# Head 0's query by itself in the first tile, latent weights in paired chunks, and two more early chunks of the input projection

## The edit

Early chunks: EARLY has chunk 5 of tile 1's wide product and chunk 0 of its latents besides the five of before. Chunk 5 is loaded in two halves into conv_acc and kfull, the latents' chunk into a free part of the arena. Paired chunks: the latents' weights come as four chunks of 256 rows in every tile (two products a chunk), not as eight of 128. The expert query of tile 0's heads 0 to 3 comes in three parts: head 0 (peer_a, 256 columns, four chunks of 256 rows), head 1 (peer_b, likewise), heads 2 and 3 (peer_01 as before). Each part has its own copy, transposes, scores and save. The numbers at which constants are loaded move with the fewer chunks.

```diff
+PAIRED = {"latent", "peer_a", "peer_b"}
+def chunks_of(which):
+    return KT // 2 if which in PAIRED else KT
...
-         + gemm("peer_00", 0, 4) + [("turn", "expert_gain"), ("peer_row",)] + gemm("peer_00", 4) + [("quarter_copy", 0)] + gemm("peer_01", 0, 1)
-         + [("turn", "peer_00"), ("keep", "peer_00")] + gemm("peer_01", 1, 2) + [("quarter_scores", 0), ("quarter_save", 0)]
-         + gemm("peer_01", 2) + [("quarter_copy", 1), ("turn", "peer_01"), ("keep", "peer_01"), ("quarter_scores", 1),
-                               ("quarter_save", 1)]
+         + gemm("peer_a", 0, 3) + [("turn", "expert_gain"), ("peer_row",)] + gemm("peer_a", 3) + [("early_copy", 0)]
+         + gemm("peer_b", 0, 2) + [("turn", "peer_a"), ("keep", "peer_a")] + gemm("peer_b", 2, 3)
+         + [("early_scores", 0), ("early_save", 0)] + gemm("peer_b", 3) + [("early_copy", 1)] + gemm("peer_01", 0, 2)
+         + [("turn", "peer_b"), ("keep", "peer_b")] + gemm("peer_01", 2, 3) + [("early_scores", 1), ("early_save", 1)]
+         + gemm("peer_01", 3) + [("early_copy", 2), ("turn", "peer_01"), ("keep", "peer_01"), ("early_scores", 2),
+                                 ("early_save", 2)]
          + gemm("peer_1") + choice(0, 1) + choice(1, 1) + [("expert_input",), ("peer_copy", 1), ("turn", "peer_1"), ("keep", "peer_1"),
                                             ("sub_scores", 1)])
...
-                  *chunks("latent", 3, 3, 4, 4, 5, 5, 6, 6),
+                  *chunks("latent", 3, 4, 5, 6),
...
-EARLY = [(1, "project", k) for k in range(5)]
+EARLY = [(1, "latent", 0)] + [(1, "project", k) for k in range(6)]
...
+        early_latent = region(3680, 2 * LATENT)
...
+        def early_parts(which, k, src):
+            if which == "latent":
+                return [(early_latent.rearrange("p (a c) -> p a c", a=2), src.rearrange("(a p) c -> p a c", p=P))]
+            if k == 5:
+                return [(early_half(k, b), src[:, b * 512:(b + 1) * 512]) for b in range(2)]
+            return [(early_home(k), src if k < 3 else src.rearrange("p (h c) -> p h c", h=4))]
...
+                if which in PAIRED:
+                    sp.dma_start(wring[:, place(n), 0:2 * cols].rearrange("p (a c) -> p a c", a=2),
+                                 dram[name][2 * k * P:2 * (k + 1) * P, col:col + cols]
+                                 .rearrange("(a p) c -> p a c", p=P)).then_inc(w_landed[place(n)], 16)
...
+            def early_copy(t, part):
+                act.wait_ge(*expert_row(t))
+                act.wait_ge(*used_all(t, ("peer_a", "peer_b", "peer_01")[part]))
+                at = (0, 256, 512)[part]
+                cols = (256, 256, 512)[part]
+                act.activation(row_b[:, at:at + cols], g[:, part, 0:cols], ACT.Copy, scale=rinv[:, 3:4]) \
+                   .then_inc(pq_saved if part == 2 else pq_early, 1)
...
+            def early_save(t, part):
+                act.wait_ge(sub_ready, part + 1)
+                at, many = ((0, 2), (2, 2), (4, 4))[part]
+                act.activation(scores[:, at:at + many, :], early_bank(part).rearrange("p (s n) -> p s n", n=KEYS),
+                               ACT.Copy).then_inc(sub_saved, 1)
```

More of the change, by code:

```diff
@@ L42 @@
            "mem_out": ("w_mem_out", 0, 1024), "peer_0": ("w_peer_query", 0, 1024),
-           "peer_00": ("w_peer_query", 0, 512), "peer_01": ("w_peer_query", 512, 512),
+           "peer_a": ("w_peer_query", 0, 256), "peer_b": ("w_peer_query", 256, 256), "peer_01": ("w_peer_query", 512, 512),
            "peer_1": ("w_peer_query", 1024, 1024)}
 TURNS = {"latents": 1, "conv": 1, "q": 2, "k": 2, "attention": 1, "mem_input": 2, "mem_query": 2,
-         "mem_probs": 2, "mem_output": 2, "peer_input": 2, "peer_0": 2, "peer_1": 2, "peer_00": 1, "peer_01": 1, "memory_keys": 4, "expert_gain": 2,
+         "mem_probs": 2, "mem_output": 2, "peer_input": 2, "peer_0": 2, "peer_1": 2, "peer_a": 1, "peer_b": 1, "peer_01": 1, "memory_keys": 4, "expert_gain": 2,
          "final_gain": 2, "x": 2}
@@ L60, in pairs, with gemm @@
     return [divmod(i, TAPS) for i in range(batch * TAP_BATCH, (batch + 1) * TAP_BATCH)]
-def gemm(which, first=0, end=KT):
-    return [("times", which, k) for k in range(first, end)]
+PAIRED = {"latent", "peer_a", "peer_b"}
+def chunks_of(which):
+    return KT // 2 if which in PAIRED else KT
+def gemm(which, first=0, end=None):
+    return [("times", which, k) for k in range(first, chunks_of(which) if end is None else end)]
 def choice(first, many=2):
@@ L255 @@
 BANK_NUMBER, BANK_AT, BANK_AFTER = bank_order()
-SECOND_BANK = {"latent": "x", "mem_query": "mem_input", "mem_out": "mem_output", "peer_0": "peer_input", "peer_00": "peer_input"}
+SECOND_BANK = {"latent": "x", "mem_query": "mem_input", "mem_out": "mem_output", "peer_0": "peer_input", "peer_a": "peer_input"}
 GAINS = [(t, args[0]) for t, name, *args in PROGRAM if name == "gain"]
@@ L467, in build @@
         pq_saved = sem("peer_query_saved")
-        pq_quarter = sem("peer_query_quarter_saved")
+        pq_early = sem("peer_query_of_first_heads_saved")
         sub_ready = sem("sub_scores_ready")
@@ L522, in early_half @@
         def early_half(k, b):
+            if k == 5:
+                return (conv_acc[:, :, :].rearrange("p c t -> p (c t)"),
+                        kfull[:, :, :].rearrange("p h d -> p (h d)")[:, 0:512])[b]
             return early_home(k)[:, b * 512:(b + 1) * 512] if k < 3 else early_home(k)[:, 2 * b:2 * b + 2, :]
@@ L526, in chunk_landed, with scores_number, early_bank @@
             return w_landed[place(n)], 16 * (n // WRING + 1)
+        def scores_number(t, banks):
+            return of_tile(t, 4, banks) + (1 if t or banks > 1 else 0)
+        def early_bank(part):
+            return g[:, 3, :] if part == 2 else g[:, part, 256:512]
         def gain_number(t, what):
@@ L531, in used_all @@
         def used_all(t, which):
-            return w_used, CHUNK_NUMBER[t, which, KT - 1] + 1
+            return w_used, CHUNK_NUMBER[t, which, chunks_of(which) - 1] + 1
         def bank_filled(t, what, n=0):
@@ L600, in weights @@
                     sp.wait_ge(w_used, n - WRING + 1)
-                sp.dma_start(wring[:, place(n), 0:cols], dram[name][k * P:(k + 1) * P, col:col + cols]) \
-                  .then_inc(w_landed[place(n)], 16)
+                if which in PAIRED:
+                    sp.dma_start(wring[:, place(n), 0:2 * cols].rearrange("p (a c) -> p a c", a=2),
+                                 dram[name][2 * k * P:2 * (k + 1) * P, col:col + cols]
+                                 .rearrange("(a p) c -> p a c", p=P)).then_inc(w_landed[place(n)], 16)
+                else:
+                    sp.dma_start(wring[:, place(n), 0:cols], dram[name][k * P:(k + 1) * P, col:col + cols]) \
+                      .then_inc(w_landed[place(n)], 16)
             def inputs(t):
@@ L612, in _ @@
             sp.dma_start(tb[:, :, :], dram["xT"]).then_inc(x_landed, 16)
-            inputs_at = {chunks_before(t, ("mem_add",) if t else ("quarter_copy", 1)) + WRING: t + 1
+            inputs_at = {chunks_before(t, ("mem_add",) if t else ("early_copy", 2)) + WRING: t + 1
                          for t in range(TILES - 1)}
             for n in range(len(CHUNKS)):
-                if n == 2:
+                if n == 1:
                     inputs(0)
@@ L622, in _ @@
                         (latent_g[:, Q_RANK:], dram["kv_latent_g"].to_broadcast([P, KV_RANK]))])
+                if n == KT:
+                    constants("memory_t", [(memkv_gT[:, :], dram["memkv_gT"]), (memn_t, dram["memT"])])
                 if n == KT + 4:
-                    constants("memory_t", [(memkv_gT[:, :], dram["memkv_gT"]), (memn_t, dram["memT"])])
-                if n == 2 * KT:
                     constants("mask", [(mask[:, :], dram["mask"][LAST * P:, :])])
@@ L630, in _ @@
                         (conv_wT[:, :, :], dram["conv_wT"]), (conv_p[:, :, :], dram["conv_p"])])
-                if n == 2 * KT + 4:
+                if n == 2 * KT:
                     constants("memory", [
@@ L634, in _ @@
                         (mem_row, dram["mem"].rearrange("(m p) d -> p m d", p=P))])
-                if n == 5 * KT:
+                if n == 5 * KT - 4:
                     constants("experts", [
@@ L642, in _ @@
                         name, col, cols = WEIGHTS[which]
-                        src = dram[name][k * P:(k + 1) * P, col:col + cols]
-                        sp.dma_start(early_home(k), src if k < 3 else src.rearrange("p (h c) -> p h c", h=4)) \
-                          .then_inc(early_landed, 16)
+                        blocks = 2 if which in PAIRED else 1
+                        src = dram[name][k * blocks * P:(k + 1) * blocks * P, col:col + cols]
+                        for home, part in early_parts(which, k, src):
+                            sp.dma_start(home, part).then_inc(early_landed, 16)
                 if n in inputs_at:
@@ L796, in keep @@
```

(79 more changed lines are left out.)

## The computation

```python
def hybrid_mixer(xn, w_in, ...):
    proj = xn @ w_in                    # 1024 x 1440: 256 query latents, 128 kv latents, 32 rope, 2*512 conv
    c_q, c_kv, k_r, conv_in = jnp.split(proj, IN_SPLITS, axis=-1)
    ...                                  # attention of 8 heads on the latents, gated convolution of 31 taps
    return jnp.concatenate([attn, u], axis=-1) @ w_mix_out

def peer_channel_mixer(hn, w_peer_query, peer_sub_keys, peer_u, peer_v):
    q = (hn @ w_peer_query).reshape(B, S, PEER_HEADS, 2, PEER_HALF_DIM)     # 1024 x 2048
    sub_scores = jnp.einsum('bshpd,hpnd->bshpn', q, peer_sub_keys)
    top_s, top_i = lax.top_k(sub_scores, PEER_TOPK)                         # 16 of 128, twice a head
    cand_s = top_s[..., 0, :, None] + top_s[..., 1, None, :]
    ...
    best_s, best_pos = lax.top_k(cand_s, PEER_TOPK)                         # 16 of 256
    expert_idx = jnp.take_along_axis(cand_i, best_pos, axis=-1)
    gates = jax.nn.softmax(best_s, axis=-1)
    ...
        u = peer_u[ib]                                                      # 128 rows of 1024 for a token
        a = jax.nn.gelu(jnp.einsum('thkd,td->thk', u, xb), approximate=False)
        w = (a.astype(jnp.float32) * gb).astype(xb.dtype)
        v = peer_v[ib]
        return jnp.einsum('thk,thkd->td', w, v)

def reference(...):
    h = h + hybrid_mixer(rms_norm(h, norm_mix_g), ...)
    h = h + memory_cross_attention(rms_norm(h, norm_mem_g), mem, ...)
    h = h + peer_channel_mixer(rms_norm(h, norm_ffn_g), ...)
    return rms_norm(h, final_norm_g)
```

## Where the time went without the edit

| what | before |
|---|---|
| median of 3 runs | 1733.69 us (1732.42 to 1735.53) |
| the profiled execution: its time, its span | 1734.66 us, 1732.9 us |
| TensorE busy | 1301.4 us (75%) |
| VectorE busy | 1276.2 us (74%) |
| GpSimd busy | 1035.3 us (60%) |
| ScalarE busy | 679.2 us (39%) |
| bytes by DMA, mean rate | 663.62 MB, 383 GB/s |
| share of DMA in the chain that ended last | 39% |

### One profiled run, no edit

The page is one execution under the profiler, slowest core; times in us unless marked ns, Lnnn a source line. Parts: engine busy times, 40 slices in busy tenths (PEclk is TensorE's granted clock), DMA queues, the critical chain, the costliest instruction groups (busy, mean ns, idle before and its releaser), DMA issues.

```text
span 1732.9 us, 14732 instructions
## 1 busy us (share of the span) xinstructions
PE 1301.4 (75%) x3836; PEld 638.2 (37%) x3836; DVE 1276.2 (74%) x2688; ACT 679.2 (39%) x1923; POOL 1035.3 (60%) x1031
## 2 busy tenths in 40 slices
PE   7999788977777677978777678987778755555655
PEld 3445335633433334643333333653333311111111
DVE  1912789887757878978755878979665998988776
ACT  1322438652422336953422244964413232122112
POOL 0000467776655657776655657777566677777773
PEclk9999999989989899998999888998998987687678
DMA  9366999999999999999999999999999999999996
GB/s 328 121 222 212 344 409 409 409 409 409 409 409 409 405 389 409 409 407 409 410 409 409 409 369 409 408 392 409 409 409 409 409 402 409 409 409 409 409 409 275
DMA packets 188740, 663.62 MB, mean 383 GB/s; under 512 B 22385, under 2 KB 27889, under 8 KB 188401
## 3 DMA queue, kind: packets, MB, share of 16 engines
q0 software_dynamic: 147456, 536.94, 78.0%
q1 hardware_dynamic: 40624, 123.91, 19.1%
q10 hardware_dynamic: 576, 1.84, 0.3%
HBM read 660.50 MB, written 2.10 MB: 382 GB/s over the span
## 4 chain that ended last, share of the span: by engine, by line
DMA 39%; PE 22%; POOL 12%; DVE 11%; issue 8%; ACT 7%; SPq 0%; DVEq 0%; ACTq 0%; POOLq 0%
DMA ring<-in_peer_v,idx 30%; POOL ring L673 12%; PE acc L1611 7%; DMA ring<-in_peer_u,idx 7%; PE g L1423 4%; DVE ring L1277 4%; ACT arena L808 2%; DVE y L1294 2%; PE g L1414 2%; DMA wring<-in_w_in 2%; PE acc L1414 2%; PE tp L1352 1%; PE g L1407 1%; PE g L1403 1%; PE tp L1547 1%
## 5 line engine op out<-in xcount | busy, mean ns | idle before, releaser
L1611 PE MATMUL acc<-ring,diag 128*128 128x512 f32 x1024 | 614.2, 731 | 339.0 <-DMA ring<-in_peer_v,idx 314.8
L673 POOL DMA_INDIRECT ring<-in_peer_u,idx x512 | 509.6, 995 | 377.1 <-DVE idx L1243 195.0
L673 POOL DMA_INDIRECT ring<-in_peer_v,idx x512 | 525.2, 1026 | 298.8 <-PE acc L1611 146.3
L1277 DVE CUSTOM_DVE_ANT_0 ring<-ring,g 128x1024 f32<-128x1024 f32 x500 | 603.3, 1214 | 64.5 <-DMA ring<-in_peer_u,idx 61.6
L1611 PEld LDWEIGHTS acc<-ring,diag 128*128 128x128 f32 x1024 | 208.0, 222 | 653.9 <-issue 581.3
L1294 DVE SCALAR_TENSOR_TENSOR y<-ring,weight,y 128x1024 f32<-128x1024 f32 x196 | 251.5, 1283 | 170.9 <-DMA ring<-in_peer_v,idx 157.6
L907 ACT ACTIVATE gelu_a<-a_all 128x2 f32<-128x2 f32 x256 | 51.6, 201 | 649.5 <-DVE a_all L1277 648.6
L1423 PE MATMUL g<-wring,ta 128*128 128x512 f32 x608 | 288.0, 616 | 9.0 <-ACT ta L823 6.5
L1423 PEld LDWEIGHTS g<-wring,ta 128*128 128x128 f32 x608 | 121.1, 202 | 164.5 <-issue 149.7
L808 ACT ACTIVATE arena<-ident,conv_wT 128x128 f32<-128x128 f32 x372 | 116.7, 388 | 33.4 <-PE tp L1547 32.9
L910 ACT ACTIVATE weight<-gate,gelu_a 128x1 f32<-128x1 f32 x512 | 123.0, 287 | 8.4
(11 more groups left out here) (219 smaller groups left out, 1123.3 us busy)
## 6 DMA issues: line engine op xcount, KB each, us to landing
wring<-in_w_peer_query SPq DMA_DIRECT2D x56, 512.0 KB, 6.9
wring<-in_w_mix_out SPq DMA_DIRECT2D x32, 512.0 KB, 6.8
wring<-in_w_mem_q SPq DMA_DIRECT2D x32, 512.0 KB, 7.2
wring<-in_w_mem_out SPq DMA_DIRECT2D x32, 512.0 KB, 6.8
wring<-in_w_in SPq DMA_DIRECT2D x27, 512.0 KB, 7.5
wring<-in_w_mem_kv SPq DMA_DIRECT2D x16, 512.0 KB, 4.6
ring<-in_peer_u,idx POOLq DMA_INDIRECT x512, 12.9
ring<-in_peer_v,idx POOLq DMA_INDIRECT x512, 12.8
```

The lines of the kernel that those rows point to most:

```text
L673: pool.indirect_dma_start(ring[:, number % RING, :], None, dram[table], bass.IndirectOffsetOnAxis(ap=idx[:, t % 2, s:s + 1], axis=0)) \
L1277: dve.tensor_tensor_reduce(out=ring[:, number % RING, :], in0=ring[:, number % RING, :], in1=row_of(t) if in_sbuf else g23, scale=1.0, sca ...
L1611: ins = pe.matmul(acc[:, b * 512:(b + 1) * 512], diag[:, n % DIAGS, :], ring[:, number % RING, b * 512:(b + 1) * 512], start=beat == 0, st ...
```

## Measured

New time over old: 0.9971, so close to no change.

The changed kernel took 1728.3 us, median of 9 runs (1725.32 to 1730.79), against 1733.55 us (1731.43 to 1736.03) of the kernel before in the same runs: ratio 0.9971, 95% interval 0.9961 to 0.998. That is 5.2 us less, clear of the noise, and within the predicted range.

What follows compares the result with a forecast made beforehand. The prediction took the kernel to be bound by its DMA engines from 200 us on; 1733.7 less 2.3 us (early chunks) and 1.5 us (split) gave 1729.9 us, range 1726.3 to 1733.6.

Steps and rivals of the forecast that it cites:

- bytes brought forward out of the full stretch: From 200 us the DMA engines are full at 409 GB/s; what counts is bytes moved ahead of that.
- The early chunks, forecast 2.3 us: Near 144 us, engines almost idle: 0.95 MB of w_in comes with the early weights, worth 2.3 us at 409 GB/s.
- The memory output product: Its last chunks, queued behind the early chunks, expected just in time; slower case: delayed 2 to 3 us, ending about 1736 us.
- The larger first chunks at the start may give or take half a us: At the kernel's start: larger first weight chunks change the time by half a us either way.
- The split, forecast 1.5 us: Before 200 us: head 0 chosen about 4 us sooner; only the room of 180 to 200 us fills, about 0.6 MB, 1.5 us.
- The first gather: After head 0's choice: the split moves it from 188.43 to about 184.5 us, which isn't 4 us of the end.
- held back by head 1's choice: VectorE's rows, from 200.56 us, stand behind ScalarE's expert input and head 1's choice; the last early scores come no sooner.
- the DMA engines do not run dry: In the full stretch: waits cost only if the DMA engines run dry, which they did not in the kernel before.
- The wait for w_in in tile 1's latents: At 218.59 us: TensorE's wait, taken as 8.12 us, gets shorter but costs only if the DMA engines run dry.

## Afterwards

### Why the prediction was right, and where it missed

The main cause of the 5.2 us: from about 200 us on the kernel before is bound by its DMA engines, at 406 to 410 GB/s to 1660 us, and the change fills DMA time that was idle ahead of that. Two of its three parts do this in a way that lasts. Tile 0's weights come earlier at the start (1730.52 us with that alone against 1733.24), and 0.95 MB of tile 1's weights come forward (1730.92 us with them and the paired later latents, against 1733.69). Both together, without the split of the query, took 1728.49 us; the whole change takes 1728.3 us. Over the eight kernels that have or leave out each part, the start is worth 2.4 us, the early chunks 2.1 us and the split -0.1 us (the means of four differences each, uncertain by about 1 us).

**That bytes brought forward out of the full stretch set the gain: right.** The ledger of the two traces has the changed kernel 7.2 us of bytes ahead at 200 us and 3.8 us ahead from 260 to 1660 us, and the spans differ by 3.9 us. The Trainium skill, "DMA: Bandwidth & Descriptors", section "Anatomy of one DMA — SWDGE (gpsimd) path", says that DMA engines don't wait on semaphores and that a wait happens on the issuing sequencer ahead of dispatch. The traces agree: where the engines run short, the issuing engine is the one that waits for a free place, as GpSimd did for 5.49 us ahead of its gather at 211.00 us.

**The early chunks, forecast 2.3 us: right.** That was 0.95 MB at 409 GB/s. The four pairs of kernels that differ in them give 3.1, 2.0, 0.4 and 2.8 us, mean 2.1; the 2.0 and the 2.8 include the pairing of the later latents, which was never run alone. The memory output product, behind them in the queue, was not delayed: TensorE is busy 5.00 of 5.00 us in both stretches from 150 to 160 us, as before.

**"The larger first chunks at the start may give or take half a us": this term was mis-sized.** It is no smaller than the early chunks: the kernel with it alone is 2.7 us faster, the change without it 3.6 us slower, the mean of four pairs 2.4 us. The prediction gave no working for its half a us. What held the start back was the number of places in the weight ring. With 128 rows of 416 floats a chunk, five places hold 1.06 MB. SyncE's rows of the timeline before (start us, length us) show the five issued by 4.96 us and no weights from then to 8.31 us, when TensorE's first products had freed places:

```profile
1.66 0.90 SPq L601 DMA_DIRECT2D wring<-in_w_in  x2
...
3.55 1.41 SPq L601 DMA_DIRECT2D wring<-in_w_in  x3
...
8.31 5.29 SPq L601 DMA_DIRECT2D wring<-in_w_in  x7
```

With 256 rows the first five chunks, four of latents and one of the wide product, are 2.2 MB. They too are issued at once, by 5.41 us, and the engines have them to move until the next issue at 9.72 us (SyncE's rows after):

```profile
3.11 1.79 SPq L632 DMA_DIRECT2D wring<-in_w_in  x3
4.94 0.47 SPq L636 DMA_DIRECT2D wring<-in_w_in  x1
...
9.72 3.55 SPq L636 DMA_DIRECT2D wring<-in_w_in  x3
```

The first 14 us as stretches, before and then after:

```profile
0.00:14.00 14.00, 6.87 (x15) 3.48 (x16) 1.39 (x2) 4.01 (x5) 0.57 (x7) 1.00 0.77 251
```

```profile
0.00:14.00 14.00, 7.42 (x16) 4.07 (x17) 1.39 (x2) 4.01 (x5) 0.58 (x7) 1.00 0.88 301
```

251 GB/s against 301: 0.7 MB more, 1.7 us at 409 GB/s. In the four traces with the new start the memory product begins at 31.98, 32.21, 31.52 and 32.43 us, in the four with the old one at 33.21, 33.99, 35.35 and 33.77 us: 2.0 us by the means. From there TensorE is nearly always busy (38.31 of 40 us from 40 to 80 us, in both), so a shift at 32 us moves what follows: the first gather is 1.8 us earlier by the means of the same two groups of four. The prediction had not followed this chain back to the start. (The constants and inputs are loaded between other chunks with the new start; what that does by itself was not measured.)

**The split, forecast 1.5 us: the mechanism right, the size zero.** The first gather did move as forecast: 7.07 us in all, of them 2.94 from the shift of all the work ahead of the rows (early weights at 140.87 us, 143.81 before), so 4.13 from the split, where 4 was forecast; the four pairs of kernels with and without the split give 4.0 to 4.5 us, reckoned the same way. VectorE's first row moved by 3.53 us, 0.6 us more than that work (0.8 to 1.2 us in the four pairs). It is held back by head 1's choice, also as forecast: head 0's exponential waits in ScalarE for the last early scores, and VectorE idles for 4.16 us.

```profile
183.16 0.60 ACT L928 ACTIVATE arena<-g 128x512 f32<-128x512 f32 x1 [1.25 <-PE g L1657]
183.78 1.28 ACT L942 ACT_TABLE_LOAD   x1
185.07 0.22 ACT L942 ACTIVATE gate<-gate 128x16 f32<-128x16 f32 x1
...
185.32 0.17 DVE L1300 TENSOR_REDUCE small<-gate 128x1 f32<-128x16 f32 x1 [4.16 <-ACT gate L942]
```

Two things failed: that the room filled by the split counts for 1.5 us at the end, and that the DMA engines do not run dry. The ring of 13 was full at 197.8 us, and then GpSimd could issue only as VectorE freed places (GpSimd's rows after):

```profile
198.53 0.93 POOL L709 DMA_INDIRECT ring<-in_peer_v,idx  x1 [0.75 <-DVE a_all L1320]
...
204.57 0.93 POOL L709 DMA_INDIRECT ring<-in_peer_u,idx  x1 [3.19 <-DVE a_all L1320]
211.00 0.93 POOL L709 DMA_INDIRECT ring<-in_peer_v,idx  x1 [5.49 <-DVE a_all L1320]
```

The last of these is the 17th gather. The kernel before issued its 17th at 211.35 us, after a wait of 2.32 us. So by 211 us the changed kernel's lead in issues had shrunk from 7.07 to 0.35 us, while its engines had already moved the bytes; from some 25 us later they moved less than 409 GB/s:

```profile
236.00:240.00 4.00, 4.00 (x11) 1.78 (x10) 3.97 (x10) 0.99 (x4) 3.39 (x3) 1.00 1.01 348
240.00:244.00 4.00, 4.00 (x10) 1.71 (x9) 4.00 (x7) 2.28 (x5) 3.08 (x4) 1.00 0.81 270
```

VectorE was late since it waited for TensorE's transposes, for 3.54 us where the kernel before waits 0.37 us:

```profile
208.90 0.69 DVE L1166 TENSOR_TENSOR tb<-tp,mix_gT 128x512 f32<-128x512 f32 x1 [3.54 <-PE tp L1395]
```

Those transposes stand behind the products of the query's second half, and the split does not bring these forward. The last of them ends at 201.64 us in the changed kernel and at 201.78 us in the kernel that only lacks the split; in the other three pairs the split moves that end by -1.0, -0.1 and +0.3 us. The chunks of the second half share the engines with the gathers, which with the split come sooner: TensorE's waits for them between 185 and 212 us are 1.9, 2.8, 4.2 and 3.4 us in the four kernels with the split, and 2.1, 1.7, 2.0 and 1.6 us in their partners without it, so more in three pairs and not in the changed kernel's own. The Trainium skill, "DMA: Bandwidth & Descriptors", section "Queues, rings and completion order", has each engine go round between the queues it has work for, so that earlier gathers would take turns from the weights; the three pairs agree, the fourth doesn't show it.

The clock added to this in the profile after. The mean granted clock was 0.66 from 205 to 210 us, a mix of its two levels of 1.2 and 2.4 GHz, after TensorE had stood idle 1.26 and 0.74 us, and there the 16 score products took 3.58 us instead of 2.05 us: 1.5 us. The same two gaps stand in the other seven traces, and the clock stayed full in six of them, so this is not shown to come from the change. (From 195 to 200 us it was 0.68, at no cost: the last 12 products of the query ran from 194.53 to 201.64 us, and from 194.50 to 201.60 us at the full clock in the change without the early chunks, where TensorE waited for the chunks instead.)

Set side by side, the traces of all kernels fit this account. The lead in bytes is from 140 to 200 us against the kernel before, in us at 409 GB/s; the lead in issues is that of the 17th gather:

| kernel | lead in bytes | lead in issues | difference | GB/s from 240 to 260 us |
|---|---|---|---|---|
| the whole change | 7.2 | 0.35 | 6.8 | 353 |
| the change with the old start | 5.1 | -1.0 | 6.2 | 345 |
| early chunks and paired later latents alone | 2.1 | -2.4 | 4.4 | 402 |
| split and paired later latents alone | 3.4 | 0.1 | 3.2 | 410 |
| the change without the early chunks | 4.8 | 2.0 | 2.8 | 409 |
| the change without the split | 4.7 | 1.85 | 2.8 | 409 |
| the new start alone | 1.3 | 1.0 | 0.3 | 406 |

In these seven traces the engines run dry where the lead in bytes is over 6 us larger than that in issues, and hardly elsewhere. The reading that fits is that a lead in bytes which the issues behind it don't follow is given back.

That does not settle why the split gains nothing in the medians. With the early chunks, both traces with the split show the dry stretch. Without them neither does, and yet the medians are only 1.4 us better (before against the split and paired later latents) and 0.8 us worse (the new start alone against the change without the early chunks) than without the split. Both of those profiled executions (1730.15 and 1728.3 us) were faster than their medians, by 2.2 and 3.1 us, while those with the dry stretch (1730.79 and 1731.84 us) were at or above theirs. That would fit a dry stretch that comes in some executions of the kernels with the split and not in others; one trace of each can't show it, and it stays open.

**The wait for w_in in tile 1's latents: forecast to get shorter and to cost nothing, and right in that, but misread in size.** The prediction has TensorE wait 8.12 us; that is the transfer from issue to landing, and TensorE waited 3.19 and 0.23 us. The wait went away, and was worth little: the kernel with the split and the paired later latents alone has no such wait either and is 1.4 us faster at most. What took it away was the pairing, not the early chunk: in none of the six traces with paired later latents does TensorE wait for w_in there, and in both where they come in eight chunks it does, 3.4 us in all before and 2.3 us with the start alone.

So the forecast of 1729.9 us, 1.6 us above the measured median, owes part of its closeness to luck: 1.5 us too much for the split and some 2.4 us too little for the start partly cancel. The three means add up to 4.4 of the 5.2 us; the rest is within their uncertainty, and the pairing of the later latents may be in it.

### What to carry to other kernels

Where a late stretch is bound by DMA bandwidth, keep a ledger of bytes by stretch for both traces: the difference at each point is the lead, and a stretch where it shrinks is where the gain is given back. A ring with a fixed number of places holds more or less work according to the size of its chunks: here five places of half-size chunks left the engines short at the very start (251 GB/s over the first 14 us, against 301), and doubling the chunks was worth 2.4 us. And starting a producer sooner was worth nothing measurable here, since its consumer's pace was set by another chain: the ring filled, and in two traces the engines ran dry later. Before counting such a lead, look up when the consumer will free the first places.

### What was unexpected in the hardware

TensorE's granted clock after the idle time at 29 to 35 us did not go with the change. TensorE is idle for 1.9 to 2.6 us ahead of the memory product in every trace. From 32 to 36 us the clock was 0.70 and 0.60 of full speed in the kernel before and in the one with the new start alone, and 1.00 in the other six, of which three have the old start and three the new one. The first four products took 3.37 and 3.39 us in the two, and 1.96 us in the others; the next four 2.2 and 1.9 us. So 1.7 of the 2.94 us by which the early weights are issued sooner in the profile after come from this, and nothing shows them to come from the change. With the new start alone, where the clock was low as before, they are issued at 143.02 us, 0.8 us sooner, and with the old start put back into the change, where it was full, at 143.08 us, 2.2 us later than in the change. The Trainium skill, "TensorE: Matmul & The Clock Gate", section "What's actually happening", says that the number of slow products at the start of one kernel varies from run to run; the traces here show such a variation in mid-kernel. The two traces of before and after alone would have put that 1.7 us down to the change.
